# A layered decoder kernel: the first weight unit loaded and split in two halves, with the later loads held behind it

**Profiler page.** The page is one execution under the profiler, slowest core; times in us unless marked ns, Lnnn a source line. Parts: engine busy times, 40 slices in busy tenths (PEclk is TensorE's granted clock), DMA queues, the critical chain, the costliest instruction groups (busy, mean ns, idle before and its releaser), DMA issues.

```text
span 1204.7 us, 14545 instructions
## 1 busy us (share of the span) xinstructions
PE 1012.9 (84%) x5570; PEld 671.7 (56%) x5570; DVE 498.5 (41%) x1256; ACT 291.9 (24%) x507; POOL 108.5 (9%) x161
## 2 busy tenths in 40 slices
PE   5999999998288878876999999999983888797750
PEld 5878888887133324332588988888861433333320
DVE  3872576546523211113655443426464232111118
ACT  3443223132011212113132332323420221111110
POOL 5000000000112111111000000000001111111110
PEclk8999999999599989999899999999996999899995
DMA  8245332255979999995522322221594999999933
GB/s 235 70 70 105 70 70 70 96 220 213 414 311 425 424 424 424 424 425 216 207 70 70 106 71 71 71 70 36 223 390 152 379 425 424 424 424 425 420 146 146
DMA packets 73141, 284.83 MB, mean 236 GB/s; under 512 B 10924, under 2 KB 27324, under 8 KB 47472
## 3 DMA queue, kind: packets, MB, share of 16 engines
q1 hardware_dynamic: 57216, 232.80, 51.2%
q10 hardware_dynamic: 5184, 33.56, 6.7%
q0 software_dynamic: 10672, 17.55, 4.0%
HBM read 280.72 MB, written 23.07 MB: 252 GB/s over the span
## 4 chain that ended last, share of the span: by engine, by line
PE 60%; DMA 14%; SPq 11%; DVE 8%; issue 3%; ACT 3%; ACTq 0%; POOLq 0%; DVEq 0%; POOL 0%
PE bank L1660 15%; PE bank L1984 14%; DMA wgu<-in_w_up 11%; PE bank L1862 9%; SPq L425 6%; SPq L430 4%; PE bank L1884 4%; PE bank L2019 2%; PE bank L1678 2%; PE bank L2052 2%; PE bank L1851 2%; PE bank L1764 1%; PE bank L1749 1%; PE bank L1687 1%; DMA xg<-h_rows,tok 1%
## 5 line engine op out<-in xcount | busy, mean ns | idle before, releaser
L1862 PE MATMUL bank<-wgu,xgt 128*64 128x512 f32 x1024 | 237.2, 616 | 31.8 <-DMA wgu<-in_w_up 28.4
L1862 PEld LDWEIGHTS bank<-wgu,xgt 128*64 128x64 f32 x1024 | 86.6, 142 | 178.2 <-issue 163.3
L1884 PE MATMUL bank<-wd,htt 128*64 128x512 f32 x512 | 116.9, 597 | 49.8 <-issue 49.8
L957 DVE TENSOR_TENSOR wl<-raw,wh 128x2048 fp32r<-128x2048 f32 x38 | 87.1, 2291 | 138.6 <-ACT wh L661 138.6
L661 ACT ACTIVATE wh<-raw 128x2048 fp32r<-128x2048 f32 x38 | 72.7, 1913 | 159.3 <-PE bank L1660 104.6
L1339 DVE TENSOR_TENSOR hh<-sg,bank 128x256 f32<-128x256 f32 x32 | 13.5, 421 | 236.3 <-ACT sg L812 236.3
L1884 PEld LDWEIGHTS bank<-wd,htt 128*64 128x64 f32 x512 | 40.4, 136 | 104.2 <-issue 104.2
L1344 DVE COPY yt<-bank 128x512 f32<-128x512 f32 x32 | 22.1, 692 | 134.9 <-PE bank L1884 134.9
L804 ACT ACTIVATE xgt<-bank,lnt 128x128 f32<-128x128 f32 x136 | 51.1, 456 | 73.6 <-PE bank L1851 73.6
L812 ACT ACTIVATE sg<-bank 128x256 f32<-128x256 f32 x32 | 12.3, 383 | 226.0 <-PE bank L1862 226.0
L1984 PE MATMUL bank<-xt_hi,wh 128*128 128x512 f32 x160 | 63.4, 396 | 0.6 <-DVE qg L1482 0.6
(11 more groups left out here) (346 smaller groups left out, 1684.6 us busy)
## 6 DMA issues: line engine op xcount, KB each, us to landing
wgu<-in_w_gate SPq DMA_DIRECT2D x64, 1024.0 KB, 23.3
wgu<-in_w_up SPq DMA_DIRECT2D x64, 1024.0 KB, 25.9
wd<-in_w_down SPq DMA_DIRECT2D x36, 1024.0 KB, 25.3
wd<-in_w_down ACTq DMA_DIRECT2D x28, 1024.0 KB, 12.3
raw<-in_w_in_even SPq DMA_DIRECT2D x16, 1024.0 KB, 6.9
raw<-in_w_in_odd SPq DMA_DIRECT2D x28, 512.0 KB, 4.4
y<-y_rows SPq DMA_DIRECT2D x8, 1024.0 KB, 8.1
h<-in_x SPq DMA_DIRECT2D x8, 512.0 KB, 4.9
```

Source lines behind the costliest of these rows:

```text
L957: dve.tensor_tensor(wl[slot][:, :, :], raw_of(u, slot)[:, :, :], wh[slot][:, :, :], ALU.subtract)\
L1862: ins = pe.matmul(bank[2][B * b:B * (b + 1), :], xgt[:, k, B * b:B * (b + 1)], wgu[s][:, b, :, k, :], start=(k == 0), stop=(k == KT - 1))
L1884: ins = pe.matmul(bank[5 + n][B * b:B * (b + 1), :], htt[:, k, B * b:B * (b + 1)], wd[s][:, b, k, n * 512:(n + 1) * 512], start=(k == 0), ...
```

**Starting point.**

| what | before |
|---|---|
| median of 3 runs | 1211.02 us (1210.79 to 1211.16) |
| the profiled execution's own time | 1206.5 us |
| its span | 1204.7 us |
| TensorE busy | 1012.9 us (84%) |
| mean granted TensorE clock | 0.948 |
| transposes of x on TensorE | 4.68 to 10.18 us |
| first matmul of unit 0, of the taps, of unit 1 | 17.77, 30.88, 31.46 us |
| all DMA, 9.0 to 10.3 and 10.3 to 17.7 us | 173 and 170 GB/s, engines 0.93 and 1.04 busy |
| small loads issued by GpSimd | 7.91 to 16.45 us |

**Task.**

```python
def even_mixer(x, w_in, i_bias, f_bias, conv_w, conv_b, ...):
    p = x @ w_in                      # (512 x 1024) @ (1024 x 4104)
    q_m, k_m, v_m, o_m, i_m, f_m, q_r, k_r, v_r, g_r = jnp.split(p, IN0_SPLITS, axis=-1)
    qk_m = jax.nn.silu(causal_depthwise_conv(jnp.concatenate([q_m, k_m], -1), conv_w, conv_b))
...
def reference(x, ...):
    h = x
    for layer in range(DEPTH):
        mix = even_mixer(h, ...) if layer % 2 == 0 else odd_mixer(h, ...)
        h = layer_norm(ALPHA * h + mix, ...)
        h = layer_norm(ALPHA * h + moe_ffn(h, ...), ...)
    return h
```

**Patch.** The first unit (512 rows) is asked for in two requests of 256 rows each, with a semaphore for each. SyncE then waits until the second has arrived before it asks for unit 1, and GpSimd waits until unit 1 has arrived before it issues the small loads. ScalarE and VectorE split the first half of the weights, then two blocks of x, then the second half, then six blocks of x. TensorE begins unit 0 on the first half and waits for each block of x in turn instead of for four.

```diff
@@ SyncE
+            for i in range(2):
+                part = xe[2 * i * P:2 * (i + 1) * P, 0:C].rearrange("(k p) c -> p k c", p=P)
+                sp.dma_start(raw[0][:, 2 * i:2 * i + 2, :], part).then_inc(raw_in[0] if i else raw_first, 16)
+            sp.wait_ge(raw_in[0], 16)
...
-            for u in range(2 * 8):
+            for u in range(1, 2 * 8):
                 load_unit(u, u % 2, xe, u % 2 * 4 * P, slice(CHUNK_COL[u // 2], CHUNK_COL[u // 2] + C))
@@ GpSimd
+            pool.wait_ge(raw_in[1], 16)
             pool.dma_start(wif[:, :, :], xe[:, GATE0:GATE0 + 8].rearrange("(k p) c -> p k c", p=P)).then_inc(gate_in, 16)
@@ ScalarE
-            for u in range(2):
-                split_xt(0, range(4 * u, 4 * u + 4))
-                split_unit(u, u)
+            act.wait_ge(raw_first, 16)
+            act.activation(wh[0][:, 0:2, :], raw[0][:, 0:2, :], ACT.Copy).then_inc(first_hi, 1)
+            split_xt(0, range(0, 2))
+            act.wait_ge(raw_in[0], 16)
+            act.activation(wh[0][:, 2:4, :], raw[0][:, 2:4, :], ACT.Copy).then_inc(w_hi, 1)
+            split_xt(0, range(2, KT))
+            split_unit(1, 1)
@@ VectorE
-            for u in range(2):
-                split_xt(0, range(4 * u, 4 * u + 4))
-                split_unit(u, u)
+            dve.wait_ge(first_hi, 1)
+            dve.tensor_tensor(wl[0][:, 0:2, :], raw[0][:, 0:2, :], wh[0][:, 0:2, :], ALU.subtract).then_inc(first_lo, 1)
+            split_xt(0, range(0, 2))
+            dve.wait_ge(w_hi, 1)
+            dve.tensor_tensor(wl[0][:, 2:4, :], raw[0][:, 2:4, :], wh[0][:, 2:4, :], ALU.subtract).then_inc(w_lo, 1)
+            split_xt(0, range(2, KT))
+            split_unit(1, 1)
@@ TensorE, even_part
                 if tiles[0] == 0:
-                    pe.wait_ge(w_lo, u + 3)
-                    if c == 0:
-                        pe.wait_ge(xt_l, 4 * (half + 1))
+                    if u:
+                        pe.wait_ge(w_lo, u + 3)
+                    else:
+                        pe.wait_ge(first_lo, 1)
...
+                        if u == 0 and i == 0 and kk == 2:
+                            pe.wait_ge(w_lo, 3)
+                        if c == 0 and i == 0:
+                            pe.wait_ge(xt_l, k + 1)
```

More of the change, by code:

```diff
@@ L307, in trunk @@
         raw_in = [sem("raw_in0"), sem("raw_in1")]
+        raw_first, first_hi, first_lo = sem("raw_first_half_in"), sem("w_first_half_hi"), sem("w_first_half_lo")
         w_hi, w_lo = sem("w_hi_ready"), sem("w_lo_ready")
```

**Estimate beforehand.** The prediction took TensorE at the start to be bound by the chain weights landed, high split, low split, first matmul. 4.7 - 1 + 2, say 5.7 us, less a small share for the taps, gave 1205.8 us, range 1204.4 to 1209.2.

**Outcome.** New time over old: 0.9954, so close to no change.

| what | before | after |
|---|---|---|
| median | 1210.79 us (5 runs, 1206.21 to 1211.16) | 1203.96 us (5 runs, 1202.73 to 1205.92) |
| ratio after to before | | 0.9954, 95% interval 0.9935 to 0.9972 |
| the profiled execution's own time | 1206.5 us | 1205.92 us |
| its span | 1204.7 us | 1204.1 us |
| mean granted TensorE clock | 0.948 | 0.947 |

The change makes the kernel faster by 5.6 us (0.46% of 1210.79; the interval is 3.4 to 7.9 us). That is the size by the ratio, which is worked out from all the runs and is not the quotient of the two medians; the medians are 6.8 us apart. The two profiled spans differ by only 0.6 us, but the profiled execution of before was quick for its kernel (1206.5 us; of 29 later runs of before seven took 1205.5 to 1206.6 us and the others 1208.5 to 1211.4, and what separates them was not found), and that of after was the slowest of its five.

What follows compares the result with a forecast made beforehand.

Steps and rivals of the forecast that it cites:

- an earlier first matmul: Start of unit 0 on TensorE: first matmul at about 13.0 us instead of 17.77, 4.7 us earlier.
- TensorE waiting for VectorE within the first tile: First tile of unit 0: blocks stagger after VectorE until 16.0 us, leaving TensorE without work for about a microsecond.
- a wait at the convolution taps: At about 25 us TensorE needs the taps: a stall of up to 3.5 us may eat part of the gain.
- what delayed unit 0: Load of unit 0: sharing DMA engines delayed it; with the queue cleared, halves land at about 10.2 and 11.5 us.
- A second step: unit 1: Load of unit 1: asked for at 11.5 us, lands near 17.2, split long before TensorE needs it at about 25.
- The clock: First ten matmuls of unit 0: with about 3 us idle the clock probably stays high, saving about 2 us.
- The other side: Unit 1 at 20 us or later, taps after 31, clock drops: about 1213 us; slower by over 0.2% had 0.04.

**Why the prediction was right, and where it was not.**

**The main cause.** The gain comes from asking for the first unit's weights in two requests and splitting each as it arrives, not from the two holds (unit 1 asked for only when unit 0 has landed, the small loads only when unit 1 has). With the halves alone, and nothing held back, the kernel took 1204.73 us against 1210.08, ratio 0.9968 (0.9956 to 0.9980); with the holding back alone it took 1209.00 us, ratio 1.0000 (0.9985 to 1.0015). With one request that was still split in halves, and with both holds, the ratio was 0.9991 (0.9978 to 1.0004), so most of the gain needs the first half's own arrival: it brought the first matmul from 16.05 to 13.22 us.

**The sum.** The prediction took 4.7 us for an earlier first matmul, lost 1 us to TensorE waiting for VectorE within the first tile, won 2 us by the clock, and kept back a little for a wait at the convolution taps: 5.2 us net, 1205.8 us. The trace has 4.55 us (17.77 to 13.22), 1.12 us, about 2.0 us (ten matmuls at 0.43 instead of 0.23 us) and 0.70 us at the taps. That makes 4.7 us; unit 1 began 4.46 us earlier, and two restarts after gaps, whose first matmul takes 0.47 instead of 0.39 us, explain part of the rest. From unit 1 on TensorE alone set the pace for some 33 us, and the gain was passed on whole. Then came what the prediction had no term for: a fall of the clock at about 63 us took 3.2 us back in this execution. In the three profiled executions with the halves unit 1 began 4.5 to 5.1 us earlier than in that of before, and the spans are only 0.6, 3.4 and 3.9 us shorter. The timed runs decide: a second set of 12 gave a ratio of 0.9963 (0.9949 to 0.9976), 4.5 us. The direction and the size were right; that this is just what unit 1 gained may be chance, since how often the clock falls at 63 us in the timed runs isn't known. The first five runs had a median of 1203.96 us, 0.4 us under the range's lower end of 1204.4; their ratio of 0.9954, on the 1211.02 us that were given, is 1205.4 us.

**Where a step failed: what delayed unit 0.** The prediction said that the weights came late because they shared the DMA engines with unit 1 and the small loads, and that an empty queue would let both halves land at 10.2 and 11.5 us. The first half did (split from 10.16 us), in part by luck: 10.2 us less the 1.35 us taken for it is a start at about 8.85 us, and by then 2.53 MB had been moved, all of x (2.10 MB) and 0.43 of the half's 0.52 MB. The second half came at 12.88 us. With unit 1 and the small loads held back and unit 0 left whole, it arrived at 12.91 us instead of 13.48: sharing was worth 0.57 us, by one execution each. Before, the small loads moved no packet until unit 0 had landed, though they were issued from 7.91 us on. From 9 us on the rest of unit 0 simply moved at half the rate that was taken for it: 164 to 199 GB/s in each microsecond from 9 to 13 us before but one (150), and 168 to 188 GB/s alone from 9 to 12 us after, with the DMA engines full, where the queue had moved 388 GB/s from 4.6 to 9 us before. The rate of one stretch was taken for another; why it halves was not found. The Trainium skill says in "DMA: Bandwidth & Descriptors", section "Queues, rings and completion order", that descriptors are consumed in ring order on each engine. The traces agree: with unit 1 asked for right behind, the first half was split from 9.86 us, no later than with unit 1 held back (10.16 us).

**A second step: unit 1.** It was forecast at 17.2 us, 5.5 to 6 us after its request, and arrived at 21.3: the request went out 1.4 us later than forecast (12.88 us), and the transfer took 8.39 us. Throughout that time the small loads were held, so they weren't what slowed it; it moved at 115 to 197 GB/s in each microsecond from 14 to 20 us. Holding them until then left TensorE waiting 0.70 us for the taps. The forecast of up to 3.5 us there was a bound from landing times of 9 to 10 us; issued behind unit 1 they landed in 3.1 to 3.3 us, which made up for most of the late start. Without the two holds that wait was gone, and unit 1 began at 26.38 instead of 27.00 us.

**The clock.** It was expected to stay high because TensorE would idle 3 us instead of 7.6. It stayed at 1.00 in all three profiled executions with the two requests (idle 2.89 to 3.30 us). But the reason is not secure: with one request split in halves TensorE ended the transposes at 10.74 us, and the clock was down at about 13.1 us, 2.3 us later; before, it ended them at 10.18 us and the clock fell at about 15.2 us, 5 us later. So an idle time of 2.9 to 3.3 us could have seen the fall as well, and its length alone doesn't settle it. The Trainium skill ("TensorE: Matmul & The Clock Gate", section "What's actually happening") says of the change to the full clock that the monitor's observation doesn't begin anew with a kernel, so that the point of the change varies by ±500 ns. The fall varies here far more: it came 2.3, 2.8 and 5 us after the last matmul in the three executions that had it. The 2 us are likely with a shorter gap, not assured.

**The other side.** Slower would have needed unit 1 after 20 us and the taps after 31 us. The first came true (21.3 us), the second didn't: they were there at 26.4 us, because the small loads, issued that late, took a third of the time.

**What to carry to other kernels.**

Where the first compute of a kernel waits on one large load followed by a conversion, ask for the load in pieces with a semaphore each and convert piece by piece: here the pieces arrived one behind the other (10.16 and 12.88 us), and the chain shrinks by about the arrival plus the conversion of what isn't needed yet. Before holding later loads back, look at which queue moved packets in the stretch in question: a load that is issued early needn't be on the engines early, and here the holds brought nothing that the timed runs show (ratio 1.0000 alone) and cost a wait of 0.70 us. Compare the stretch where a change acts, not two profiled spans: here the spans differed by 0.6 us and the timed runs by 5.6.

**What was not expected of the hardware.**

Loads of the same weights, in rows of 2 KB, ran at very different rates with the DMA engines equally full: in the kernel after, unit 0 at 168 to 188 GB/s (two requests of 512 KB, 9 to 12 us), and unit 2, once unit 1 had landed, at 389 GB/s (one request of 1 MB, 21.5 to 22 us) with a share of 1.04. It isn't the size of the request: unit 0 as one request of 1 MB ran at 147 and 174 GB/s from 10 to 12 us. What makes the difference wasn't tried.

The clock also fell without any idle time: in four of six profiled executions it went to 0.50 in or just behind the eight matmuls of four rows of input (the rows of m), at about 63 us in the kernel after, while TensorE counted as busy throughout, and cost 1.6 to 3.2 us. A busy TensorE is not a TensorE at its full clock.
